# The end of a three-layer network's last feed-forward: order of the down product, of the last activations, and of the final norm

## What was changed

The tail of the last down product goes over the four activations in turn, each through all eight blocks; a bank is closed at the last activation. The list of waits for the weights of the last two pairs stands ahead of the new loop as it stood ahead of the old one, and the loop waits for each pair's weights again. VectorE multiplies activation 20 ahead of the last convolution, and ScalarE makes its high part ahead of the last gelu. VectorE, not GpSimd, makes the low part of activation 21. The residual is multiplied by the norm's weight into another buffer, and by the root afterwards, two blocks in one instruction; the stores go out two blocks at a time.

```diff
+        final_t = buf[0]
...
-                for t in range(KT):
-                    sp.wait_ge(sem("out_ready"), t + 1)
-                    sp.dma_start(out[:, t, :], resid[:, t, :]).then_inc(sem("out_done"), 16)
-                sp.wait_ge(sem("out_done"), 16 * KT)
+                for j in range(4):
+                    two = slice(2 * j, 2 * j + 2)
+                    sp.wait_ge(sem("out_ready"), j + 1)
+                    sp.dma_start(out[:, two, :], final_t[:, two, :]).then_inc(sem("out_done"), 16)
+                sp.wait_ge(sem("out_done"), 16 * 4)
...
                     w = [arrived(f"dn{n}", c, 0) for c in range(PAIR_N - LAG, PAIR_N)]
+                    rest = range(FT - 2 * LAG, FT)
+                    if n == 2:
+                        for f in rest:
+                            w = arrived("dn2", f // 2, 0)
+                            pe.wait_ge(sem("act_ready"), FT * n + f + 1)
+                            for cb in range(KT):
+                                last = down_tile(n, f, cb, w)
+                                if f == FT - 1 and cb % 2:
+                                    close(last, ("dn", n, cb // 2))
+                        return
+                    w = [arrived(f"dn{n}", c, 0) for c in range(PAIR_N - LAG, PAIR_N)]
                     for cb in range(KT):
-                        if cb == 1:
-                            after_first()
-                        for f in range(FT - 2 * LAG, FT):
+                        for f in rest:
...
+                gate_high(2, FT - 2)
                 gelu_of(FT - 1)
-                gate_high(2, FT - 2)
                 gate_high(2, FT - 1)
...
-                for f in (FT - 2, FT - 1):
-                    act_low_part(2, f)
+                act_low_part(2, FT - 2)
...
+                    if f == FT - 1:
+                        gated(2, f - 1, slice(0, S))
                     eng.wait_ge(sem("grid_in"), f + 1)
...
-                    if f >= 1:
+                    if 1 <= f < FT - 1:
                         gated(2, f - 1, slice(0, S))
...
                 gated(2, FT - 1, slice(0, S))
+                eng.wait_ge(sem("act_high"), 3 * FT)
+                eng.wait_ge(sem("act_ready"), 3 * FT - 1)
+                v.tensor_tensor(act_low(FT - 1), act_value(FT - 1), act_high(FT - 1).bitcast(F32), ALU.subtract).then_inc(sem("act_ready"), 1)
...
+                for kt in range(KT):
+                    own.go(v.tensor_scalar(final_t[:, kt, :], resid[:, kt, :], pcol("norm_final", kt), None, ALU.mult))
                 norm_root(7)
-                for kt in range(KT):
-                    v.scalar_tensor_tensor(resid[:, kt, :], resid[:, kt, :], pcol("norm_final", kt), rstd[:, :], ALU.mult, ALU.mult)\
-                        .then_inc(sem("out_ready"), 1)
+                own.settle()
+                for j in range(4):
+                    two = final_t[:, 2 * j:2 * j + 2, :]
+                    v.tensor_tensor(two, two, spread(rstd[:, :], [P, 2, S]), ALU.mult).then_inc(sem("out_ready"), 1)
```

More of the change, by code:

```diff
@@ L752, in down_pair, with feed_forward @@
                     last.then_inc(sem("unit_used"), 1)
-                def feed_forward(n, after_gate=lambda c: None, after_first=lambda: None):
+                def feed_forward(n, after_gate=lambda c: None):
                     for c in range(PAIR_N):
```

## The program it belongs to

```python
def conv_ffn(h, w_up, taps, conv_b, w_down, rows):
    a, g = jnp.split(h @ w_up, 2, axis=-1)
    ...
    gc = gc.reshape(bsz, t, f) + conv_b
    return (a * jax.nn.gelu(gc, approximate=False)) @ w_down

    x = x + g2 * conv_ffn(h2, w_up[l], conv_w[l], conv_b[l], w_down[l], rows)
    ...
    return rmsnorm(x, norm_final)

def rmsnorm(x, gain):
    xf = x.astype(jnp.float32)
    y = xf * lax.rsqrt(jnp.mean(xf * xf, axis=-1, keepdims=True) + EPS)
    return (y * gain.astype(jnp.float32)).astype(x.dtype)
```

## The kernel as it stood

| what | value |
|---|---|
| time, median of 3 (lowest, highest) | 1353.63 us (1353.45, 1357.34) |
| the profiled execution: its own time, and its span | 1348.84 us, 1347.0 us |
| TensorE matmul busy in the whole span | 1229.9 us (91%) |
| VectorE busy | 960.5 us (71%) |
| ScalarE busy | 639.9 us (48%) |
| idle time of TensorE from 1300 us on, before the down product's first matmul of a tile (L739) | 7.7 us: 4.7 released by GpSimd's low parts (L1739), 3.0 by VectorE's weight low parts (L1818) |
| last weight low part (L1818) ends | 1315.66 us |
| low part of activation 19 (L1739) | starts at 1313.98 us, takes 2.27 us |
| low part of activations 20 and 21 (L1739) | start at 1321.03 us, together 1.42 us |
| last residual add ends / sum of squares ends / root ready | 1335.83 / 1338.38 / 1340.61 us |
| last product of the norm ends | 1343.98 us |

### Its profile

One profiled execution on the slowest core, in us unless ns is written; L12 is line 12 of the kernel. 1 busy time (PEld: TensorE's weight loads), 2 busy tenths in 40 slices (PEclk: granted clock), 3 DMA queues, 4 the chain that ended last, 5 costly groups with the idle time before them and its releaser, 6 DMA issues.

```text
span 1347.0 us, 21933 instructions
## 1 busy us (share of the span) xinstructions
PE 1229.9 (91%) x9222; PEld 1141.1 (85%) x9222; DVE 960.5 (71%) x1332; ACT 639.9 (48%) x847; POOL 220.2 (16%) x139
## 2 busy tenths in 40 slices
PE   3998989988899999899889899999799897999995
PEld 3887878777899999896668899899789787999994
DVE  6767575554389885756874688785568936999994
ACT  4464343344544445645557575544533245444452
POOL 0000000000244443000000133222000003344431
PEclk9999899899899999899899999999899998999997
DMA  7441001000677765353333688785343223545530
GB/s 270 137 160 63 3 30 64 0 1 1 215 255 250 251 219 188 126 176 106 106 101 109 232 289 312 275 279 173 109 144 122 97 93 115 172 160 185 185 126 31
DMA packets 122657, 199.75 MB, mean 148 GB/s; under 512 B 3264, under 2 KB 111168, under 8 KB 112320
## 3 DMA queue, kind: packets, MB, share of 16 engines
q1 hardware_dynamic: 117664, 168.11, 36.9%
q0 software_dynamic: 3456, 25.17, 5.1%
q10 hardware_dynamic: 1440, 5.08, 1.1%
HBM read 197.30 MB, written 1.05 MB: 147 GB/s over the span
## 4 chain that ended last, share of the span: by engine, by line
PE 61%; DVE 25%; ACT 7%; issue 5%; DMA 1%; POOL 0%; DVEq 0%; ACTq 0%
PE bank L652 12%; PE bank L653 12%; PE bank L654 11%; DVE buf L2542 7%; DVE ring_r L1818 6%; PE bank L739 3%; PE bank L740 3%; PE bank L741 3%; ACT high L1239 3%; PE bank L929 2%; DVE work L2107 2%; PE bank L668 2%; DVE work L2103 2%; PE bank L917 2%; PE bank L1131 1%
## 5 line engine op out<-in xcount | busy, mean ns | idle before, releaser
L652 PE MATMUL bank<-part,high 128*128 128x256 f32 x1664 | 477.8, 287 | 48.2 <-DVE part L1825 31.9
L653 PE MATMUL bank<-part,high 128*128 128x256 f32 x1664 | 472.0, 284 | 0.0
L654 PE MATMUL bank<-part,ring_r 128*128 128x256 f32 x1664 | 471.6, 283 | 0.0
L1818 DVE TENSOR_TENSOR ring_r<-ring,high 128x2048 fp32r<-128x2048 f32 (+1 forms) x155 | 342.6, 2217 | 120.8 <-ACT high L1239 120.1
L1239 ACT ACTIVATE high<-ring 128x2048 fp32r<-128x2048 f32 x155 | 295.7, 1910 | 170.6 <-PE bank L654 128.8
L652 PEld LDWEIGHTS bank<-part,high 128*128 128x128 f32 x1664 | 319.8, 192 | 55.1 <-issue 26.9
L653 PEld LDWEIGHTS bank<-part,high 128*128 128x128 f32 x1664 | 320.2, 192 | 1.6 <-issue 1.5
L654 PEld LDWEIGHTS bank<-part,ring_r 128*128 128x128 f32 x1664 | 319.4, 192 | 0.0
L1745 POOL TENSOR_TENSOR ring_r<-ring,high 128x512 fp32r<-128x512 f32 x44 | 87.7, 1992 | 491.8 <-ACT high L1239 491.8
L739 PE MATMUL bank<-part,high 128*128 128x256 f32 x528 | 150.9, 286 | 10.3 <-DVE ring_r L1818 5.7
L1739 POOL TENSOR_TENSOR part<-buf,part 128x256 fp32r<-128x256 f32 x66 | 119.3, 1810 | 230.8 <-ACT part L1306 230.8
(11 more groups left out here) (279 smaller groups left out, 1590.2 us busy)
## 6 DMA issues: line engine op xcount, KB each, us to landing
ring<-in_wide SPq DMA_DIRECT2D x122, 1024.0 KB, 5.9
ring<-in_down SPq DMA_DIRECT2D x33, 1024.0 KB, 4.8
buf<-in_wide POOLq DMA_DIRECT2D x24, 1024.0 KB, 7.1
con<-in_cons SPq DMA_DIRECT2D x1, 1536.0 KB, 11.1
ring<-in_wide SPq DMA_DIRECT2D x2, 576.0 KB, 7.0
buf<-in_wide ACTq DMA_DIRECT2D x1, 1024.0 KB, 5.4
buf<-in_wide SPq DMA_DIRECT2D x1, 1024.0 KB, 5.3
buf<-in_ctx_t ACTq DMA_DIRECT2D x1, 1024.0 KB, 5.2
```

Source lines behind the costliest of these rows:

```text
L652: mm(bank, ah, bh, start=start, stop=False, skip_group_check=shared)
L653: mm(bank, ah, bl, start=False, stop=False, skip_group_check=shared)
L654: return mm(bank, al, bh, start=False, stop=stop, skip_group_check=shared)
L1818: v.tensor_tensor(low, raw, hi.bitcast(F32), ALU.subtract).then_inc(sem("unit_low"), 1)
```

## Measured

The kernel needs nearly the same time, 0.44% less.

| | before | changed |
|---|---|---|
| time, median of 20 runs each (lowest, highest) | 1353.33 us (1348.73, 1359.83) | 1348.35 us (1339.64, 1354.34) |
| ratio, 95% interval | | 0.9956 (0.9936 to 0.9975) |
| profiled execution: its own time, and its span | 1348.84 us, 1347.0 us | 1354.34 us, 1352.5 us |

The account below looks back on a forecast made before the run. TensorE was taken as the bound at the end, idle before it runs. The tail ending 6.3 us earlier, plus wider products and stores, was to save 7 us together: 1346.5 us expected, 1343 to 1350 holding it 8 times in 10.

Parts of the forecast that it names:

- The 4.7 us of waiting for activation 20 are filled.: Down product's tail on TensorE: 42 matmuls of activations 18 and 19 fill the 4.7 us wait for activation 20.
- The 3 us of waiting for the weights stay.: Ahead of the down product's tail: TensorE still waits 3 us for the weights of both last pairs.
- The clock drops to half for some 3 to 4 us, which costs 1.5 to 2 us.: TensorE in the tail: the same idle stretch drops the clock again for 3 to 4 us, costing 1.5 to 2.
- The residual's adds and squares hide under the norm's 3.47 us.: After the tail: residual pairs end 1.6 us behind it, the last square at 2.3, under the norm's 3.47 on TensorE.
- The wide products and stores save the rest of a 7 us sum.: Final norm: four wide products take about 2.4 us against 3.25; larger last stores give some tenths back.

## Looking back

### Why it became 0.44% faster, and where the forecast was off

**The main cause.** The loop order of the down product's tail. Going over the activations, TensorE has 48 matmuls to do for activations 18 and 19 while it used to stand idle for activation 20. With this loop order alone the kernel took 1346.92 us, a ratio of 0.9956 to before (0.9928 to 0.9983), as with the whole change (0.9956); with everything but the loop order it took 1352.82 us, 0.9999. Counted from the end of the last low part of the weights to the norm's first matmul, the end went from 19.25 us to 14.31, and to 14.40 with the loop order alone.

**"The 4.7 us of waiting for activation 20 are filled."** They were, from the first matmul on: in the changed kernel's trace TensorE waits once, for the weights, and then no more. Activation 20 came 1.6 us after the weights (3.3 forecast). Activation 21 came 6.8 us after them, as forecast.

**"The 3 us of waiting for the weights stay."** They did: TensorE waited 3.3 us (3.0 before), since the list of waits for both weight units still stands ahead of the new loop. Without that list the stretch from the weights to the norm went from 14.31 to 10.03 us and the kernel to 1341.27 us, 0.9898 of before (0.9873 to 0.9923).

**"The clock drops to half for some 3 to 4 us, which costs 1.5 to 2 us."** This term was mis-sized, and it is the step that missed. That the clock drops was right. That the idle stretch brings it is shown by the run without the list of waits, where TensorE had no gap over 0.9 us and the clock was 1.00 throughout; in the other five traces, with 2.9 to 3.4 us of waiting here, it fell to half. But in the changed kernel's trace it stayed at half for some 6 us after the matmuls began again: 29 of them in 6.1 us, which at full speed take 3.4 (0.117 us each, as 49 in 5.72 us just before the idle stretch in the kernel before), a cost of 2.7 us. The forecast's 3 to 4 us came from no stretch at this place: in the kernel before, the half clock lasted there from near 1316.5 to 1326.8 us, across the wait for activation 20. So the tail took 14.31 us in place of the 12.9 forecast, and the norm began 4.9 us earlier and not 6.3. With the old final norm and the same instructions on TensorE it was at half for some 3.4 us, and the tail took 13.18 us: the forecast's figure occurs, but it is one of several.

The Trainium skill's page "TensorE: Matmul & The Clock Gate" says in the section "Part 1: The HAM clock gate (the "warmup" mystery)" that the number of slow matmuls at the start of a kernel is not fixed, since it varies from run to run of one kernel. These traces show the like in the middle of a kernel: some 6 us at half after the matmuls began again in one, some 3.4 us in another whose TensorE instructions are the same, after idle stretches of 3.3 and 3.4 us.

**"The residual's adds and squares hide under the norm's 3.47 us."** They did: adds ended 1.15 us behind the tail (1.6 forecast), and from the norm's first matmul to the root it took 5.69 us, as before (5.70).

**"The wide products and stores save the rest of a 7 us sum."** The products took 2.50 us (2.4 forecast) against 3.25, and root to end 5.70 us against 6.39, a saving of 0.69 us; with the old norm put back alone it was 6.45 us.

**What the change has that does nothing.** The new order of the last activations. Activation 20 came 4.5 us earlier, and in the block-by-block tail TensorE then waited 4.2 us for activation 21; in the tail by activations, leaving this order out cost 0.1 us. It should count once the wait for the weights ahead of the tail is gone: there TensorE came to activation 20 some 3.6 us after the weights, and the old order brings it after 6.1, so some 2.5 us would be waited. That is an estimate from two traces; it was not tried.

**The sum.** Forecast 7.1 us under the before of its time (1353.63 to 1346.5); the traces show 5.64 us from the weights on, the medians 5.0 us, the means 5.9 us (3.4 to 8.7 by the interval). Of the 1.5 us between forecast and traces some 0.9 are the clock's term (2.7 us against 1.5 to 2); the other 0.5 or so lie in the tail too and were not told apart.

### What to carry to other kernels

When an accumulation waits for its last operands, put the loop over operands outside and that over output blocks inside, as far as the banks allow: each operand then brings a whole set of matmuls, and only the last one's arrival is exposed. Then look for what still stands ahead of the loop: one list of waits for all operands takes back what the order gives, and here the idle TensorE paid twice, 3.3 us by waiting and some 2.7 us by the matmuls that followed at half clock. Making one of two operands earlier is worth nothing where the same loop step waits for the other.

### What the runs showed of the hardware that was not expected

The time at half clock after much the same idle stretch: the changed kernel's TensorE was idle for 3.3 us, its clock fell to half within that, and then it ran 6.1 us at 0.51 of the clock; with the old norm it was idle for 3.4 us at a clock of 1.00, and the clock fell to half only some 0.8 us after the matmuls had begun again, for some 3.4 us. In the run without the list of waits, gaps of 0.9 and 0.3 us changed nothing, at 1.00.

The spread of one kernel's runs, 1339.64 to 1354.34 us for the changed one, is three times what the change saves, and the profiled execution can lie at either end of it: it was 5.5 us longer in span than that of before, from a kernel that is 5.0 us faster by the medians. The spread goes with the granted clock: of the changed kernel's runs the two with a mean clock of 0.968 took 1339.64 and 1340.40 us, the three with 0.956 or 0.957 took 1350.59 to 1354.34 us. Laid on each other at an event near the change, the same two traces show 5.64 us.
